# A two-layer transformer forward on one core: norm squares by halves, the pooling gate on VectorE, a shorter routing chain and an earlier first weight stream

### What is the reference?

```python
# D_MODEL 1024, SEQ 256, context 256, two layers, 16 experts of width 512, all float32
def rms_norm(x, g):
    xf = x.astype(jnp.float32)
    y = xf * lax.rsqrt(jnp.mean(xf * xf, axis=-1, keepdims=True) + EPS)
    return (y * g.astype(jnp.float32)).astype(x.dtype)

def adaln(cond, w, b):
    return jnp.split(jax.nn.silu(cond) @ w + b, 6, axis=-1)
...
def pool_mixer(u, w_pool, pool_scale):
...
        mean = (cg[:, hi] - cg[:, lo]) / count
        outs.append(jnp.einsum('bld,de->ble', mean - uf[:, :, ch], w_pool[g].astype(jnp.float32)))
    return (jnp.concatenate(outs, axis=-1) * pool_scale.astype(jnp.float32)).astype(u.dtype)

def grouped_moe(u, w_router, b_router, w_gate, w_up, w_down):
    s = jax.nn.sigmoid(jnp.einsum('bld,de->ble', u, w_router).astype(jnp.float32))
    sb = s + b_router.astype(jnp.float32)
    grp = sb.reshape(sb.shape[:-1] + (N_GROUPS, EXPERTS_PER_GROUP))
    group_score = jnp.sum(lax.top_k(grp, 2)[0], axis=-1)
    sel_group = jnp.argmax(group_score, axis=-1)
    in_group = (jnp.arange(N_EXPERTS) // EXPERTS_PER_GROUP) == sel_group[..., None]
    _, idx = lax.top_k(jnp.where(in_group, sb, -jnp.inf), TOP_K)
    w_sel = jnp.take_along_axis(s, idx, axis=-1)
    w_sel = w_sel / jnp.sum(w_sel, axis=-1, keepdims=True)
    gates = jnp.sum(jax.nn.one_hot(idx, N_EXPERTS, dtype=jnp.float32) * w_sel[..., None], axis=-2).astype(u.dtype)
    y = jnp.zeros_like(u)
    for e in range(N_EXPERTS):
        h = jax.nn.silu(u @ w_gate[e]) * (u @ w_up[e])
        y = y + gates[..., e:e + 1] * (h @ w_down[e])
    return y

def reference(...):
...
    for layer in range(DEPTH):
...
        sh1, sc1, g1, sh2, sc2, g2 = adaln(cond_l, w_mod[layer], b_mod[layer])
        u_l = modulate(rms_norm(h_l, norm1_g[layer]), sh1, sc1)
...
        if layer % 2 == 0:
            y_c, y_l = even_mixer(u_c, u_l, w_in[j], w_out[j], lbs[j], a_norm_g[j], rpb[j], ctx_out)
        else:
            y_l = pool_mixer(u_l, w_pool[j], pool_scale[j])
...
        h_l = h_l + g1 * y_l
        h_l = h_l + g2 * grouped_moe(modulate(rms_norm(h_l, norm2_g[layer]), sh2, sc2),
                                     w_router, b_router, w_gate[layer], w_up[layer], w_down[layer])
...
    return rms_norm(h_l, final_g)
```

### What does the change do?

The squares for the root mean square norms are taken over half rows, each as soon as its half of `h` has been added, with the division by D put into the activation's scale; the two half sums are added with the epsilon in one VectorE operation. For the norms behind the expert layers the squares are issued inside the branch in which no expert overflows. The multiplication of the pooling weights by their gate row moves from GpSimd (one operation on 128x2048) to VectorE (two on 128x1024), behind the norm's modulation. The first row tile of the second norm is scaled ahead of the second tile's mean. Routing: the pair sums go to one buffer with one maximum over six, `first_max` compares and weights in one operation for each row tile, places are counted from one and not from zero, and the overflow flag is computed later. SyncE no longer waits for the constants and parameters before the first four modulation quarters; the fourth quarter comes as two transfers with semaphores of their own. The masks are loaded after the input transposes instead of during the first quarters. Between the layers TensorE runs three filling matmuls and not four.

```diff
@@ -169,6 +169,7 @@
 
 ROWS = ((2, 0), (5, 1), (6, 2), (7, 3), (8, 0), (11, 1))
 EARLY_ROWS = 4
+QUARTER_HALF = 1
 EARLY_STORES = 5
 COLUMNS = ((4, 0), (3, 1), (10, 0), (9, 1))
 OUT_AT = (8, 10, 12, 14)
@@ -314,7 +315,7 @@
         w_lo = [area(4, [PW], split), area(12, [PW], split), area(4, [PW], out_low_split), area(20, [PW], split)]
 
         pT = area(0, [8, T], M)
-        sq_out = yg
+        sq_out = area(4, [2 * F], M)
         fin = area(8, [NT, D], M)
 
         ss = small[:, 256:260]
@@ -366,8 +367,9 @@
             sem("pool_u"), sem("pool_ps"), sem("pool_T"), sem("pool_Ta"), sem("pool_y"), sem("pool_h"))
 
         n_sq, n_ms, n_rstd, fin_out = sem("n_sq"), sem("n_ms"), sem("n_rstd"), sem("fin_out")
-        MODROW_ZERO, GAIN_ONES, ATD_ZERO, GATE_ONES, POOL_GATED = 1, 2, 3, 4, 5
+        MODROW_ZERO, GAIN_ONES, ATD_ZERO, GATE_ONES = 1, 2, 3, 4
         NORM_MOE, NORM_POOL, NORM_LAST = (0, 2), 1, 3
+        BY_COLUMNS, BY_ROWS = ((0, 0), (1, 0), (0, 1), (1, 1)), ((0, 0), (0, 1), (1, 0), (1, 1))
 
 
         STEPS = ("p_ready", "xg_ps", "xT_act", "xT_dve", "g_done", "silu", "PT_ps", "PT", "u_done", "hid",
@@ -443,7 +445,8 @@
             return ring_b[:, (s + 2) % RING, :] if s < MRING - RING else ring[:, (N_MOE0 + s) % RING, :]
 
         def m_landed(m):
-            return 32 * sum(1 for x in range(m % MRING, m + 1, MRING) if x != M_POOL)
+            first = 16 if m % MRING == QUARTER_HALF else 0
+            return first + 32 * sum(1 for x in range(m % MRING, m + 1, MRING) if x != M_POOL)
 
         def m_what(m):
             l, r = (0, m) if m < M_POOL else (1, m - M_POOL - 1)
@@ -506,8 +509,6 @@
 
             sp.dma_start(h[:], x[0].rearrange("(t p) d -> p t d", p=P)).then_inc(s_x, 16)
             sp.dma_start(cx, ctx[0].rearrange("(t p) d -> p t d", p=P)).then_inc(s_x, 16)
-            sp.wait_ge(s_cst, 16)
-            sp.wait_ge(s_par, 64)
             for n, item in enumerate(RING_A):
                 if n == N_MOE0 - 1:
                     for part in range(2):
@@ -522,6 +523,10 @@
                 else:
                     src = w_out[0][:, item[1] * F:(item[1] + 1) * F]
                 src = src.rearrange("(k p) n -> p k n", p=P)
+                if n == 3:
+                    sp.dma_start(slot_as(n, 2)[:, 0], src[:, 0]).then_inc(m_loaded[QUARTER_HALF], 16)
+                    sp.dma_start(slot_as(n, 2)[:, 1], src[:, 1]).then_inc(loaded[n % RING], 16)
+                    continue
                 sp.dma_start(slot_as(n, src.shape[1]), src).then_inc(loaded[n % RING], 16)
 
             def overflow_moe(l):
@@ -575,9 +580,12 @@
                 if s == 0 and MPOS[b]:
                     pe.wait_ge(mod_rows, MPOS[b])
                 n = SLOT_A[("mod", b, s)]
-                pe.wait_ge(loaded[n % RING], landed(n))
                 w = slot(n).rearrange("p (k j n) -> p k j n", k=2, j=4)
                 for kk in range(2):
+                    if n == 3 and kk == 0:
+                        pe.wait_ge(m_loaded[QUARTER_HALF], 16)
+                    elif n == 3 or kk == 0:
+                        pe.wait_ge(loaded[n % RING], landed(n))
                     k = 2 * s + kk
                     for j in range(4):
                         last = mm(psum[MOD_BANK][32 * j:32 * j + 32, :], csil[:, k, :], w[:, kk, j, :],
@@ -1023,7 +1031,7 @@
 
 
             pe.wait_ge(MAIN["sc_add"], 4 * PAIRS)
-            keep_clock(6, 4)
+            keep_clock(6, 3)
             pe.wait_ge(s_wpool, 32)
             bands = m_slot(M_POOL)[:, 8 * T:16 * T].rearrange("p (t g n) -> p t g n", t=NT, g=4)
             for g in range(4):
@@ -1036,9 +1044,8 @@
                         last = mm(psum[g][:, cc * T + near:(cc + 1) * T], u2[:, st, k * P:(k + 1) * P],
                                   bands[:, st, g, near:T], start=st == 0, stop=st == NT - 1)
                 last.then_inc(pool_ps, 1)
-            pe.wait_ge(pool_T, 1)
+            pe.wait_ge(pool_T, 3)
             pe.wait_ge(pool_Ta, 1)
-            pe.wait_ge(pool_chain, POOL_GATED)
             w = m_slot(M_POOL)[:, 0:8 * T].rearrange("p (g n) -> p g n", g=8)
             for tt in range(NT):
                 for gh in range(2):
@@ -1216,12 +1223,15 @@
             out_high(6)
             out_high(7)
 
-            def stats(norm, *ready):
-
-                for tt in range(NT):
-                    act.wait_ge(*ready[tt])
-                    A(sq_out, h[:, tt], ACT.Square, accum_out=ss[:, tt:tt + 1]).then_inc(n_sq, 1)
-                    act.wait_ge(n_sq, NT * norm + tt + 1)
+            def squares(norm, parts, ready):
+
+                for n, (tt, nh) in enumerate(parts):
+                    act.wait_ge(*ready[n])
+                    if n:
+                        act.wait_ge(n_sq, 4 * norm + n)
+                    cols = slice(nh * F, (nh + 1) * F)
+                    A((yg if norm in NORM_MOE else sq_out)[:, cols], h[:, tt, cols], ACT.Square, scale=D ** -0.5,
+                      accum_out=ss[:, 2 * nh + tt:2 * nh + tt + 1]).then_inc(n_sq, 1)
 
             def load_table(func):
 
@@ -1297,7 +1307,7 @@
                     outputs_high(s, n)
                 return go
 
-            def moe(l):
+            def moe(l, norm):
                 load_table(ACT.Sigmoid)
                 act.wait_ge(s_col, 96 + 32 * l)
                 act.wait_ge(s_stored, 16 * EARLY_STORES)
@@ -1314,20 +1324,21 @@
                             places_out(OVER, n, 0)
                             hidden(OVER, n)
                             outputs_high(OVER, n)
+                    squares(norm, BY_COLUMNS, [(L["h_ready"], NT * (l + 1))] * 4)
                 with act.Else():
                     count_skipped(act, "act")
+                    last = 4 * ((l + 1) * PAIRS - 1)
+                    squares(norm, BY_COLUMNS, [(MAIN["sc_add"], last + n + 1) for n in range(4)])
 
             act.wait_ge(y_done, 2 * NT)
-            stats(NORM_MOE[0], (h1_ready, 3), (h1_ready, 4))
-            moe(0)
-            stats(NORM_POOL, (L["h_ready"], 1), (L["h_ready"], 2))
+            squares(NORM_MOE[0], BY_COLUMNS, [(h1_ready, n + 1) for n in range(4)])
+            moe(0, NORM_POOL)
             act.wait_ge(pool_ps, 2)
             for g in range(2):
                 last = A(pT[:, 2 * g:2 * g + 2, :], psum[g][:].rearrange("p (a b) -> p a b", a=2), ACT.Copy)
             last.then_inc(pool_Ta, 1)
-            stats(NORM_MOE[1], (pool_h, 2), (pool_h, 4))
-            moe(1)
-            stats(NORM_LAST, (L["h_ready"], 3), (L["h_ready"], 4))
+            squares(NORM_MOE[1], BY_ROWS, [(pool_h, n + 1) for n in range(4)])
+            moe(1, NORM_LAST)
 
 
         @block.vector
@@ -1612,10 +1623,10 @@
             for n in range(NT, 2 * NT):
                 residual(n)
 
-            def mean_square(norm, tiles=range(NT)):
-                for tt in tiles:
-                    dve.wait_ge(n_sq, NT * norm + tt + 1)
-                    V.tensor_scalar(ms[:, tt:tt + 1], ss[:, tt:tt + 1], 1.0 / D, EPS, ALU.mult, ALU.add).then_inc(n_ms, 1)
+            def mean_square(norm, tiles, squared):
+                dve.wait_ge(n_sq, 4 * norm + squared)
+                V.scalar_tensor_tensor(ms[:, tiles], ss[:, tiles], EPS, ss[:, tiles.start + 2:tiles.stop + 2], ALU.add,
+                                       ALU.add).then_inc(n_ms, tiles.stop - tiles.start)
 
             def norm_mod(norm, gain, shift, done, before):
 
@@ -1631,20 +1642,18 @@
                 dve.wait_ge(done, before + 8)
 
 
-            def norm_only(norm, done, before):
-
-                for tt in range(NT):
-                    dve.wait_ge(n_rstd, NT * norm + tt + 1)
-                    V.tensor_scalar(u2[:, tt].rearrange("p (k m) -> p k m", k=KC),
-                                    h[:, tt].rearrange("p (m k) -> p k m", k=KC), rstd[:, tt:tt + 1], None,
-                                    ALU.mult).then_inc(done, 1)
-                dve.wait_ge(done, before + NT)
+            def norm_only(norm, tt, done):
+
+                dve.wait_ge(n_rstd, NT * norm + tt + 1)
+                V.tensor_scalar(u2[:, tt].rearrange("p (k m) -> p k m", k=KC),
+                                h[:, tt].rearrange("p (m k) -> p k m", k=KC), rstd[:, tt:tt + 1], None,
+                                ALU.mult).then_inc(done, 1)
 
             def modulated(dst, src, l, k):
                 return V.tensor_scalar(dst, src, mod2T[:, l, 0, k:k + 1], mod2T[:, l, 1, k:k + 1], ALU.mult, ALU.add)
 
             G, s_, sbi = rs[:, 0:8], rs[:, 16:48], rs[:, 48:80]
-            d1, d2, d3 = rs[:, 80:104], rs[:, 104:120], rs[:, 120:128]
+            two = rs[:, 80:128]
             gsc, gm, w4 = rs[:, 128:136], rs[:, 136:138], rs[:, 138:146]
             m16, o1, m2 = rs[:, 146:178], rs[:, 178:210], rs[:, 210:242]
             t32, red, gts = rs[:, 242:274], rs[:, 274:276], rs[:, 276:308]
@@ -1662,8 +1671,10 @@
             def first_max(dst, src, n, weights, tmp):
 
```

(94 more changed lines are left out.)

### Where does the old version spend its time?

The page is one execution under the profiler, slowest core; times in us unless marked ns, Lnnn a source line. Parts: engine busy times, 40 slices in busy tenths (PEclk is TensorE's granted clock), DMA queues, the critical chain, the costliest instruction groups (busy, mean ns, idle before and its releaser), DMA issues.

```text
span 857.3 us, 9566 instructions
## 1 busy us (share of the span) xinstructions
PE 772.8 (90%) x3919; PEld 403.4 (47%) x3919; DVE 338.9 (40%) x623; ACT 198.7 (23%) x368; POOL 73.2 (9%) x101
## 2 busy tenths in 40 slices
PE   1699999999998899899999999876999999999983
PEld 0376676557655676524335342324643535334331
DVE  2353347558603655603233241226622314223213
ACT  3134224323203553301111021111411102111101
POOL 3100000000072540100000000002100000000000
PEclk9899999999998999999999999997999999999998
DMA  9977757707658949999999999999839999999991
GB/s 353 412 283 295 285 209 287 293 2 295 269 81 281 64 149 422 419 421 422 419 421 420 421 422 421 421 409 419 351 131 424 421 420 420 422 420 421 422 412 57
DMA packets 50047, 285.92 MB, mean 334 GB/s; under 512 B 5136, under 2 KB 6216, under 8 KB 19280
## 3 DMA queue, kind: packets, MB, share of 16 engines
q1 hardware_dynamic: 46720, 277.89, 79.5%
q0 software_dynamic: 3056, 6.81, 5.3%
q10 hardware_dynamic: 224, 0.57, 0.2%
HBM read 284.16 MB, written 1.07 MB: 333 GB/s over the span
## 4 chain that ended last, share of the span: by engine, by line
PE 65%; DMA 14%; DVE 10%; SPq 6%; ACT 2%; issue 1%; POOL 1%; ACTq 0%; POOLq 0%; DVEq 0%
PE bank L911 20%; PE bank L939 11%; DMA sb_ring<-in_w_up 7%; SPq L504 6%; DMA sb_ring<-in_w_mod 4%; PE bank L583 3%; PE bank L669 3%; PE bank L666 3%; PE bank L641 3%; PE bank L642 3%; PE bank L643 3%; DMA sb_mixer_arena<-in_rpb 3%; PE bank L892 2%; PE bank L893 2%; PE bank L954 2%; PE bank L955 1%
## 5 line engine op out<-in xcount | busy, mean ns | idle before, releaser
L911 PE MATMUL bank<-sb_ring,sb_gathered 128*64 128x512 f32 x512 | 142.3, 595 | 6.7 <-DMA sb_ring<-in_w_up 6.3
L911 PE MATMUL bank<-sb_ring_b,sb_gathered 128*64 128x512 f32 x512 | 142.1, 595 | 4.8 <-DMA sb_ring_b<-in_w_gate 2.4
L911 PEld LDWEIGHTS bank<-sb_ring,sb_gathered 128*64 128x64 f32 x512 | 43.8, 137 | 77.9 <-issue 66.9
L911 PEld LDWEIGHTS bank<-sb_ring_b,sb_gathered 128*64 128x64 f32 x512 | 44.0, 137 | 74.4 <-issue 73.3
L939 PE MATMUL bank<-sb_ring,sb_moe_arena 128*64 128x512 f32 x256 | 72.5, 610 | 4.1 <-ACT sb_moe_arena L1278 4.1
L939 PE MATMUL bank<-sb_ring_b,sb_moe_arena 128*64 128x512 f32 x256 | 70.8, 595 | 2.7 <-ACT sb_moe_arena L1278 2.7
L1757 DVE TENSOR_TENSOR sb_moe_arena<-sb_moe_arena,bank 128x512 f32<-128x512 f32 x16 | 17.3, 1078 | 125.7 <-PE bank L911 125.7
L1771 DVE SCALAR_TENSOR_TENSOR sb_moe_arena<-bank,sb_moe_arena 128x512 f32<-128x512 f32 x32 | 22.6, 746 | 109.4 <-PE bank L939 109.4
L583 PE MATMUL bank<-sb_ring,sb_small 128*32 128x512 f32 x384 | 49.1, 636 | 14.5 <-DMA sb_ring<-in_w_mod 14.5
L669 PE MATMUL bank<-sb_mixer_arena,sb_ring 128*128 128x256 f32 (+1 forms) x192 | 57.1, 451 | 0.0
L1274 ACT ACTIVATE sb_moe_split<-sb_moe_arena 128x512 fp32r<-128x512 f32 x32 | 20.2, 631 | 128.3 <-DVE sb_moe_arena L1771 127.9
(11 more groups left out here) (250 smaller groups left out, 1085.3 us busy)
## 6 DMA issues: line engine op xcount, KB each, us to landing
sb_ring<-in_w_mod SPq DMA_DIRECT2D x24, 2048.0 KB, 12.5
sb_ring_b<-in_w_gate SPq DMA_DIRECT2D x32, 1024.0 KB, 17.0
sb_ring_b<-in_w_up SPq DMA_DIRECT2D x32, 1024.0 KB, 20.3
sb_ring<-in_w_down SPq DMA_DIRECT2D x32, 1024.0 KB, 24.8
sb_ring<-in_w_gate SPq DMA_DIRECT2D x32, 1024.0 KB, 21.6
sb_ring_b<-in_w_down SPq DMA_DIRECT2D x32, 1024.0 KB, 22.9
sb_ring<-in_w_up SPq DMA_DIRECT2D x32, 1024.0 KB, 22.9
sb_ring<-in_w_in SPq DMA_DIRECT2D x8, 2048.0 KB, 17.5
```

Of the source, the lines that this page charges most:

```text
L911: last = mm(bank[64 * e:64 * e + 64, :], xT[:, k, at:at + 64], w[e][:, k * F:(k + 1) * F], start=k == 0, stop=k == KC - 1, tile_position=( ...
```

### How long did it take before?

| | |
|---|---|
| measured, median of 3 | 860.48 us (855.81 to 861.09) |
| profiled execution, its own time | 859.07 us |
| its span | 857.3 us |
| TensorE busy | 772.8 us (90%) |
| VectorE, ScalarE, GpSimd busy | 338.9, 198.7, 73.2 us |
| read from HBM | 284.16 MB, 333 GB/s over the span |
| last pair's two low-part subtractions (L1776), layer 0 and layer 1 | 5.62 and 1.35 us |
| second norm's last square, and the final norm's two, end | 609.45, and 849.83 us |

### What happened to the run time?

The edit saved 1.2% of the run time.

The changed kernel takes 849.83 us (median of 5, 849.3 to 851.34) against 860.34 us of the kernel before in the same comparison. The ratio is 0.9882 with a 95% interval of [0.9867, 0.9897], so the change saves about 10.2 us. The forecast was 847.3 us, a saving of 13.2. The profiled execution took 849.3 us, its span 847.2 us.

A forecast was written before the change was run, and what follows sets the result against it. The prediction took the kernel as bound by arriving weights wherever the experts run; savings of 4 us at the start, 8 between the expert layers and 1.2 in the tail sum to 13.2, so 847.3 us, range 843.5 to 852.5.

The forecast's parts named there:

- only the work outside the transfer-bound stretches counts: Whole kernel: work saved while weight transfers run without a break at 421 GB/s is worth nothing, including first-expert-layer normalisation and routing.
- The start, put at 4 us: Start of the kernel, modulation quarters: earlier issue, masks out of the stream and a split last quarter save 4 us.
- Its first term: Start of the kernel: issuing the modulation quarters at once closes a gap of about 2 us.
- The second term: Start of the kernel: the masks' 0.5 MB leaves the stream ahead of the third and fourth quarters, 1.2 us.
- The third: Start of the kernel: with the last quarter in two parts, only half its products (1 us) follow the landing.
- The way to the other side: Start: 8 MB issued first starve parameter loads, products wait until about 31 us, 11 us lost, 862 us; slower: 0.03.
- The hold-up of VectorE by GpSimd, put at 4.2 us: Between the expert layers: VectorE's two subtractions beside GpSimd's gate product fall from 5.62 to 1.35 us, saving 4.2 us.
- The squares, put at 2 us between the layers: Between the expert layers: half squares taken as the adds end leave about 0.7 us after the last add, saving 2 us.
- The second norm, put at 1 us: Between the expert layers: halves and earlier scaling of the first tile save about 1 us.
- The routing, put at 0.8 us: Between the expert layers: some seven short linked steps dropped, of which 0.8 us counts, since clock-keeping products limit the rest.
- The tail, put at 1.2 us: End of the kernel: squares under the adds and one power save 1.2 us.

### Why was the forecast right in direction and 3 us too large?

The time fell from 860.3 to 849.8 us; the forecast was 847.3, within 843.5 to 852.5. The main cause of the gain is the time outside the two stretches that the weight transfers fill: the start of the kernel, worth 2.4 us (with the start alone undone the kernel took 852.28 us), and the passage between the two expert layers, behind which the first gate product came 8.2 us earlier, 5.0 to 5.1 us more than the 3.1 to 3.2 us that the kernel had gained by the end of the mixer. The largest single piece of this passage is the pooling gate's move from GpSimd to VectorE: 4.3 us at its place, 2.1 to 2.6 us of the whole time (with it alone undone the kernel took 851.9 us). The pieces of the passage add up: 4.3 us of the gate and 1.6 of earlier squares, less 1.6 that a low clock took back, and 0.7 of routing, make 5.0 us.

Of the 10.1 us between the two traces, 2.2 have no cause that is shown in the change: 1.0 in the attention stretch, and 1.2 behind the last transfer. Without them 7.9 us of the forecast 13.2 came, and that the measured time lies as near to the forecast as it does is in part luck.

**That only the work outside the transfer-bound stretches counts** held. From 637 to 822 us the transfers ran at 421 GB/s as before, and the lead of 8.2 us at the first gate product of the second layer was 8.3 us at its last pair. The routing of the first expert layer brought its first gate product forward by 0.8 us more than the mixer's end (362.17 to 358.22 us, 3.95 less), and at the end of that layer the lead was 3.2 us, what the mixer had brought.

**The start, put at 4 us, was the first step that failed.** Its first term, 2 us for issuing the modulation quarters at once, was nothing: the first product came at 16.59 us in both kernels, and at 17.0 us with the two waits put back alone, though the quarters were issued at 7.7 us and not 1.8. Between the new time of issue and the old one the input, the context and the constants already occupied the transfers, as the windows show (columns: length, busy times, PEclk, DMA share, GB/s; the kernel before first, then the kernel after):

```profile
1.80:7.70 5.90, 0.00 (x0) 0.01 (x1) 0.00 (x0) 1.28 (x1) 4.17 (x5) 1.00 0.94 347
```

```profile
1.80:7.70 5.90, 0.00 (x0) 0.00 (x0) 0.00 (x0) 1.28 (x1) 4.17 (x5) 1.00 0.93 347
```

The earlier issue moved no more bytes in this stretch. The step from "issued at 7.66 us" to "a gap of 2 us" should have been read from such a window of the kernel before. The second term, the masks' 0.5 MB out of the stream, was right: the third quarter came 1.3 us earlier. The third, half a quarter's product behind the landing, gave 0.8 us in this trace (32.5 against 34.6 us for the end of the fourth quarter's products, less 1.3), but not in each: of six kernels with this split, two ran the third quarter's product in 3.42 and 2.94 us and not in 1.92, at a granted clock of 0.67 and 0.64 in that stretch, and there the two halves went as one, with no gap between them. From the first quarter's product to the projections it took 24.1 and 24.3 us in these two, 23.4 to 23.5 in the other four. Together the three terms gave 2.1 us at the projections, and 2.4 us of the whole time.

The way to the other side that the forecast named, that the weights issued first would starve the small parameter loads and hold all products back until about 31 us, did not occur: the first matmul on the parameters came at 8.05 us and not 7.72, and the first quarter's product at 16.59 us.

**The hold-up of VectorE by GpSimd, put at 4.2 us, was right at its place and wrong as a term of the sum.** The two subtractions took 1.35 us instead of 5.62, and with the gate back on GpSimd 5.61 us again. The Trainium skill, SBUF — State Buffer, section "Who interferes with whom", says that a VectorE instruction with two SBUF inputs contends with a GpSimd instruction that reads SBUF, and that the order of issue decides which of the two blocks. The trace agrees: in the kernel before the first subtraction, issued 0.14 us ahead of GpSimd's product, is unharmed (the scatter's first matmul follows it at 578.73 us), and the second ends, at 583.51 us, only after the product's 4.93 us, which end at 582.96. VectorE's own two products (2.36 us together) fitted its wait for the pooling sums, as forecast. But with the gate back on GpSimd the first gate product of the second layer came only 2.65 us later, not 4.3, and the whole time rose by 2.1 to 2.6 us; the rest went to the clock, which comes next.

**What the forecast left out is TensorE's clock, 1.6 us given back.** It took the pooling sums' time as fixed. In the kernel before, the hold-up had already brought the granted clock down: it was 0.50 from 583.5 to 590.5 us. The four filling matmuls took 5.96 us and reached almost to the sums, and these ran at 1.00 (2.4 GHz) in 5.54 us:

```profile
586.42 5.96 PE L836 MATMUL bank<-sb_cst 128*128 128x512 f32 x8 [0.78 <-DVE sb_h L1765]
...
593.30 5.54 PE L1036 MATMUL bank<-sb_ring_b,sb_moe_arena 128*128 128x256 f32 x32 [0.92 <-DVE sb_moe_arena L1630]
```

Without the hold-up, three filling matmuls run at full clock in 2.84 us, TensorE stands idle for 2.46 us, and the sums start at the low clock (0.53 over their first 2.8 us, so mostly 1.2 GHz) and take 7.23 us. With five filling matmuls in place of three the gap was 0.75 us and the sums took 5.54 us, and from the first scatter add to the first gate product it was 1.7 us less. What that is worth in the whole time isn't shown, as the intervals of the two times (848.73 and 849.83 us) overlap. So a fixed count of filling matmuls bridges half as much at full clock (three took 2.84 us, and 5.22 us at the low clock with the gate back on GpSimd), and the change cut the count from four to three just where the hold-up went away.

**The squares, put at 2 us between the layers, gave 1.6.** From the last add to the mean it was 3.11 us and is 1.54; with whole squares, but issued inside the branch like the halves, it was 2.03. So 1.1 us come from issuing them there and 0.5 us from the halves. The forecast had left about 0.7 us behind the last add, and 1.54 remained.

**The second norm, put at 1 us, gave nothing that reached the end.** Five filling matmuls stand between the pooling products and the router's transposes, and their end binds: 611.77 us before and 604.25 us after are the router's first transposes in the chain, 7.5 us apart, as the copies of the sums were (598.96 and 591.45). With three of them in place of five the way from the pooling products to the first gate product was 1.2 us shorter. The forecast had noticed such a limit for the routing and not here.

**The routing, put at 0.8 us, gave 0.7**: 7.5 us of lead at the transposes became 8.2 at the first gate product.

**The tail, put at 1.2 us, gave 0.6.** VectorE's last operation ends 8.9 us earlier where the last pair's result was 8.3 us earlier; with whole squares 0.5 of it is lost. It is so little because the kernel before already scaled the first row tile while the second was being squared: its first scaling began 2.8 us behind the last add, and now it is 2.6 us. The span ends another 1.2 us earlier, but not by a step of the forecast. In both kernels the output's transfers end 2.3 us behind VectorE's last operation; what differs is the time from there to the end of the span, 2.05 us before and 0.80 after (two windows of the kernel before, then two of the kernel after):

```profile
852.95:855.25 2.30, 0.00 (x0) 0.00 (x0) 0.00 (x1) 0.00 (x0) 0.00 (x0) 0.50 0.75 301
855.25:857.30 2.05, 0.00 (x0) 0.00 (x0) 0.00 (x0) 0.00 (x0) 0.00 (x0) 0.50 0.00 0
```

```profile
844.07:846.40 2.33, 0.00 (x0) 0.00 (x0) 0.00 (x1) 0.00 (x0) 0.00 (x0) 0.50 0.98 392
846.40:847.20 0.80, 0.00 (x0) 0.00 (x0) 0.00 (x0) 0.00 (x0) 0.00 (x0) 0.50 0.00 0
```

It is 0.8 to 0.9 us in the traces of all seven changed kernels; of the kernel before there is one trace, and the cause stays open.

Terms that held or nearly held: 0.8 of routing, 1.2 of masks, 1 of the halved quarter, 2 of squares, and, at its place, 4.2 of hold-up. Terms that failed: 2 us for the early issue, 1 us for the second norm, half of the tail, and the clock that wasn't in the sum. The 1.0 us gained in the attention stretch and the 1.2 us at the very end made the sum look better than it was.

### What carries over to other kernels?

Before counting on an earlier issue, read how full the transfers are between the old and the new time of issue: here they ran at 0.94 of their share, and nothing was gained. Where filling matmuls bridge a wait, every gain on the other engines changes what they must bridge: too few leave a gap and a low clock (1.7 us here), too many hide the gain (1.2 us here). And an operation on GpSimd is not free because GpSimd is idle: look which VectorE instruction, with two inputs in SBUF, meets it (two such took 5.62 us here and not 1.35).

### What did the runs show of the hardware that was not expected?

Behind a gap of 1.26 us, 2.84 us of filling and a gap of 2.46 us, the next matmuls started at a granted clock of 0.53, and the 32 matmuls of the sums took 7.23 us instead of 5.54. A slower chain can therefore leave the matmuls behind it faster: with the gate back on GpSimd, filling and sums together took 10.8 us against 12.5 in the changed kernel.
